# Transposes of x before its normalisation, convolution parameters in another buffer, and half a weight piece in the transposed-rows buffer

### What is the reference?

```python
def rms_norm(x, g, eps=1e-6):
    return x * lax.rsqrt(jnp.mean(x * x, axis=-1, keepdims=True) + eps) * g

def reference(x, ...):
    for i in range(2):
        mixer = diff_attention if i == 0 else conformer_conv
        x = x + mixer(rms_norm(x, mixer_norm), ...)
        x = x + hier_moe(rms_norm(x, ffn_norm[i]), ...)
    return x

def hier_moe(h, ...):                      # 4 groups of 8 experts
    g_prob = softmax(t @ w_rg + b_rg)      # best group of each token
    e_all = einsum('nd,gde->nge', t, w_re) + b_re
    # best two experts of that group; weights g_p * softmax of the two logits
    for e in range(32):
        hid = silu(t @ w_gate[e]) * (t @ w_up[e])
        y = y + combine[:, e:e + 1] * (hid @ w_down[e])
    return y
```

### What was edited?

- For attention and both expert phases x itself is transposed, in attention's case before its norm is known. In attention the row scale is applied where the projection leaves PSUM, in the router at the logits; the router's gain is multiplied into its weights once. `h`, which the gathers still read, is written by ScalarE.
- The first projection's weights come in two halves, with x's second row tile between them. The contraction is split over partitions in another order ("(c p)" for "(p c)").
- The convolution's parameter rows stand at the end of `scratch` instead of in `h`.
- The matrix products with zeros that opened the accumulators of the experts' output are gone; the first pair's product opens them.
- Once the logits are done, `hT` takes the first half of expert 6's gate piece, and the ring takes the other half.

```diff
-        conv["rows"] = h[:, 1, 0:4, :]
+        conv["rows"] = scratch[:, SCRATCH - BANK:].rearrange("q (a b) -> q a b", a=4)
 ...
+                    if isinstance(i, int) and e == SPLIT:          # SPLIT = 6
+                        sp.wait_ge(piece_used, at - RING + 1)
+                        sp.dma_start(ring[at % RING][:, 2048:], up_src(p["moe_w_gate"], l, e)[:, 2048:]).then_inc(
+                            arrived[at % RING], 16)
+                    if isinstance(i, int) and at == base + RING - 1:
+                        sp.wait_ge(M[l]["logits"], NT)
+                        sp.dma_start(hT[:].rearrange("q c k -> q (c k)"),
+                                     up_src(p["moe_w_gate"], l, SPLIT)[:, 0:2048]).then_inc(split_half_loaded, 16)
 ...
+            sp.dma_start(x[:, 0, :], x_in[0, 0:P, :]).then_inc(x_loaded[0], 16)
+            sp.dma_start(att["junk"][0:KC, :], p["attn_norm"]...).then_inc(first_gain_loaded, 16)
+            sp.dma_start(first[:, 0:4], chunks(IN_ORDER[0])[:, 0:4]).then_inc(first_half_loaded, 16)
+            sp.dma_start(x[:, 1, :], x_in[0, P:T, :]).then_inc(x_loaded[1], 16)
+            sp.dma_start(first[:, 4:KC], chunks(IN_ORDER[0])[:, 4:KC]).then_inc(arrived[ATT_BASE], 16)
 ...
+                sp.dma_start(norm_gain[:, 4 + l, :], p["ffn_norm"][l].rearrange("(c q) -> q c", c=KC),
+                             allow_slow_non_contiguous=True).then_inc(params_loaded, 16)
 ...
+            def turn_x(ph, t):
+                if ph == 0:
+                    pe.wait_ge(x_loaded[t], 16)
+                for half in range(2):
+                    if ph > 0:
+                        pe.wait_ge(x_ready[ph], 2 * t + half + 1)
+                    for j in range(4):
+                        mm = pe.transpose(psum[:, 4 + 2 * t + half, j * P:(j + 1) * P],
+                                          x[:, t, (4 * half + j) * P:(4 * half + j + 1) * P], ident)
+                    mm.then_inc(rows_turned[ph], 1)
 ...
     (attention, input projection)
+                        if n == 0 and c == KC // 2:
+                            turn_x(0, 1)
+                            has_arrived(pe, ATT_BASE)
     (attention, output product; the convolution's has turn_x(3, 0) at the same place)
+                        if (half, t, c) == (1, 1, 2):
+                            turn_x(1, 0)
 ...
     (convolution, before its first product)
-                keep_awake(4)
+                turn_rows(2)
                 ... the four transposes of the parameters
-                keep_awake(3)
-                turn_rows(2)
-                keep_awake(2, 3)
+                keep_awake(1, 3)
 ...
-                turn_rows(2 * l + 1, first_tile)
-                start_from_zero((2,))
-                logits(1)
-                start_from_zero((3,))
-                keep_awake(6)
+                logits(0, 0)
+                turn_x(ph, 1)
+                logits(0, 1)
+                for half in range(2):
+                    logits(1, half)
+                keep_awake(11)
 ...
-                keep_awake(3)
+                keep_awake(2)
+                pe.wait_ge(rows_ready[ph], 2)
 ...
     (ScalarE, norm)
+                    if ph % 2 == 1:
+                        act.wait_ge(rstd_ready[ph], t + 1)
+                        nc.scalar.activation(h[:, t].rearrange("q c k -> q k c"), ..., ACT.Copy,
+                                             scale=st["rstd"][:, t:t + 1]).then_inc(rows_ready[ph], 1)
     (ScalarE, projection out of PSUM)
-                    nc.scalar.activation(dst, psum[:, n % 2, :], ACT.Copy).then_inc(A["qkv_out"], 1)
+                    nc.scalar.activation(dst, psum[:, n % 2, :], ACT.Copy,
+                                         scale=st["rstd"][:, n % 2:n % 2 + 1]).then_inc(A["qkv_out"], 1)
 ...
     (VectorE, norm of the convolution)
-                    if ph == 2 and t == 1:
-                        dve.wait_ge(C["params_turned"], 1)
     (VectorE, join of a mixer's output and x)
-                    if t == 1:
-                        turned_in(ph, 0)
-                    normalise(ph, t)
-                turned_in(ph, 1)
+                    for half in range(2):
+                        dve.wait_ge(rows_turned[ph], 2 * t + half + 1)
+                        V.tensor_copy(hT[:, 4 * half:4 * half + 4, t * P:(t + 1) * P], ...)
+                    dve.wait_ge(rms_ready, NT * ph + t + 1)
+                    V.reciprocal(st["rstd"][:, t:t + 1], st["rms"][:, t:t + 1]).then_inc(rstd_ready[ph], 1)
     (VectorE, attention, after the heads of product 7)
+                        dve.wait_ge(params_loaded, 16 * PARAM_DMAS)
+                        for l in range(2):
+                            link(V.tensor_tensor(router_w[:, l], router_w[:, l],
+                                                 wide(norm_gain[:, 4 + l, :], 2, [P, KC, CHOICES]), ALU.mult))
     (VectorE, route)
+                for t in range(NT):
+                    ins = V.scalar_tensor_tensor(out=lg[:, t, :], in0=psum[:, 5, 64 * t:64 * t + CHOICES],
+                                                 scalar=st["rstd"][:, t:t + 1], in1=router_b[:, l, :], op0=ALU.mult,
+                                                 op1=ALU.add)
```

More of the change, by code:

```diff
@@ L216, in build @@
         hT_ready = [sem(f"hT_ready_{n}") for n in PHASES]
-        hT_other = [sem(f"hT_other_{n}") for n in PHASES]
+        hT_other = {2: sem("hT_other_conv")}
+        rstd_ready = {ph: sem(f"rstd_{PHASES[ph]}") for ph in (0, 1, 3)}
         first_gain_loaded = sem("first_gain_loaded")
+        first_gain_turned = sem("first_gain_turned")
+        first_half_loaded = sem("first_half_loaded")
+        split_half_loaded = sem("split_half_loaded")
         gains_loaded = sem("gains_loaded")
@@ L295, in load_moe, with step @@
                 load(base + 1, up_src(p["moe_w_up"], l, 0))
-                with sp.Fori(0, 5) as i:
+                def step(i, k):
+                    e, at = 6 * i + (k + 1), base + 2 + 3 * k
+                    if isinstance(i, int) and e == SPLIT:
+                        sp.wait_ge(piece_used, at - RING + 1)
+                        sp.dma_start(ring[at % RING][:, 2048:], up_src(p["moe_w_gate"], l, e)[:, 2048:]).then_inc(
+                            arrived[at % RING], 16)
+                    else:
+                        load(18 * i + at, up_src(p["moe_w_gate"], l, e), at % RING)
+                    if isinstance(i, int) and at == base + RING - 1:
+                        sp.wait_ge(M[l]["logits"], NT)
+                        sp.dma_start(hT[:].rearrange("q c k -> q (c k)"),
+                                     up_src(p["moe_w_gate"], l, SPLIT)[:, 0:2048]).then_inc(split_half_loaded, 16)
+                    load(18 * i + at + 1, down_src(l, 6 * i + k), (at + 1) % RING)
+                    load(18 * i + at + 2, up_src(p["moe_w_up"], l, e), (at + 2) % RING)
+                for k in range(6):
+                    step(0, k)
+                with sp.Fori(1, 5) as i:
                     for k in range(6):
[L298 to L301, removed]
+                        step(i, k)
                 at = base + 92
@@ L308, in _, with chunks @@
             sp.dma_start(con[:, 0:C_BEFORE], consts_in[:, 0:C_BEFORE]).then_inc(identity_loaded, 16)
[L309 to L311 removed]
+            sp.dma_start(x[:, 0, :], x_in[0, 0:P, :]).then_inc(x_loaded[0], 16)
+            sp.dma_start(att["junk"][0:KC, :], p["attn_norm"].rearrange("o (c q) -> (o c) q", c=KC)).then_inc(
                 first_gain_loaded, 16)
             w = p["diff_w_in"][0]
[L314 removed]
+            def chunks(n):
+                return w[:, n * 512:(n + 1) * 512].rearrange("(c p) f -> p c f", c=KC)
+            first = ring[ATT_BASE][:].rearrange("q (c f) -> q c f", c=KC)
+            sp.dma_start(first[:, 0:4], chunks(IN_ORDER[0])[:, 0:4]).then_inc(first_half_loaded, 16)
+            sp.dma_start(x[:, 1, :], x_in[0, P:T, :]).then_inc(x_loaded[1], 16)
+            sp.dma_start(first[:, 4:KC], chunks(IN_ORDER[0])[:, 4:KC]).then_inc(arrived[ATT_BASE], 16)
             sp.dma_start(con[:, C_BEFORE:], consts_in[:, C_BEFORE:]).then_inc(consts_loaded, 16)
             for n, name in enumerate(("diff_q_gain", "diff_k_gain")):
[L317 removed]
+                sp.dma_start(att["gains"][:, n, :], p[name][0].partition_broadcast(P)).then_inc(consts_loaded, 16)
             for n in range(1, 6):
[L319 removed]
+                load(ATT_BASE + n, chunks(IN_ORDER[n]))
             sp.dma_start(att["subln"], p["diff_subln"][0].partition_broadcast(P)).then_inc(lambda_params_loaded, 16)
@@ L354, in _, with turn_rows @@
         def _(pe):
-            def turn_rows(ph, between=None):
+            def turn_rows(ph):
                 for r in range(4):
                     t, half = r // 2, r % 2
-                    if r == 2 and between:
-                        between()
                     if half == 0:
@@ L452, in attention @@
                     if n < 2:
[L453 to L454 removed]
```

(62 more changed lines are left out.)

56 lines of the change are left out of this document (34 added, 22 removed).

### Where does the old version spend its time?

The page is one execution under the profiler, slowest core; times in us unless marked ns, Lnnn a source line. Parts: engine busy times, 40 slices in busy tenths (PEclk is TensorE's granted clock), DMA queues, the critical chain, the costliest instruction groups (busy, mean ns, idle before and its releaser), DMA issues.

```text
span 1225.2 us, 19277 instructions
## 1 busy us (share of the span) xinstructions
PE 1162.3 (95%) x8020; PEld 659.9 (54%) x8020; DVE 300.5 (25%) x776; ACT 261.2 (21%) x609; POOL 48.7 (4%) x51
## 2 busy tenths in 40 slices
PE   6998999999999999899989999999999999999898
PEld 3445557555555544444448855655555555544443
DVE  3455353111111111111128953411111111111111
ACT  2257420111111111111123661111111111111111
POOL 0000000020000000000002810000000000000000
PEclk9999999999999999999999999999999999999999
DMA  9893026999999999999999333599999999999996
GB/s 336 275 347 138 31 107 263 416 415 408 428 427 429 428 428 428 429 428 431 428 400 414 143 138 137 184 420 422 428 426 427 429 428 428 428 428 428 428 428 263
DMA packets 54595, 436.57 MB, mean 356 GB/s; under 512 B 16273, under 2 KB 16625, under 8 KB 29969
## 3 DMA queue, kind: packets, MB, share of 16 engines
q1 hardware_dynamic: 53296, 434.10, 85.7%
q10 hardware_dynamic: 576, 1.05, 0.2%
q0 software_dynamic: 672, 0.71, 0.2%
HBM read 434.79 MB, written 1.05 MB: 356 GB/s over the span
## 4 chain that ended last, share of the span: by engine, by line
PE 75%; DMA 20%; ACT 2%; DVE 1%; issue 1%; SPq 0%; ACTq 0%; DVEq 0%
PE psum L666 28%; DMA ring<-in_moe_w_up 19%; PE psum L697 13%; PE psum L708 8%; PE psum L462 6%; PE psum L543 5%; PE psum L482 2%; PE psum L653 2%; PE psum L588 2%; PE psum L676 2%; DMA ring<-in_diff_w_in 1%; PE psum L372 1%; PE psum L610 1%; PE psum L389 1%; PE psum L528 1%
## 5 line engine op out<-in xcount | busy, mean ns | idle before, releaser
L666 PE MATMUL psum<-ring,scratch 128*64 128x256 f32 x4096 | 476.5, 381 | 22.4 <-DMA ring<-in_moe_w_gate 13.7
L666 PEld LDWEIGHTS psum<-ring,scratch 128*64 128x64 f32 x4096 | 285.4, 137 | 192.1 <-issue 52.7
L697 PE MATMUL psum<-ring,scratch 128*64 128x512 f32 x1024 | 231.4, 593 | 9.7 <-DMA ring<-in_moe_w_down 8.1
L1442 DVE TENSOR_TENSOR scratch<-scratch,psum 128x256 f32<-128x256 f32 x64 | 38.5, 602 | 514.0 <-ACT scratch L1013 514.0
L697 PEld LDWEIGHTS psum<-ring,scratch 128*64 128x64 f32 x1024 | 73.0, 137 | 131.5 <-issue 122.0
L1024 ACT ACTIVATE scratch<-psum 64x512 f32<-64x512 f32 x128 | 75.7, 592 | 312.7 <-PE psum L697 311.2
L708 PE MATMUL psum<-scratch,router_w 128*128 128x512 f32 x256 | 118.4, 605 | 2.8 <-ACT scratch L1024 2.8
L462 PE MATMUL psum<-ring,hT 128*128 128x512 f32 x192 | 86.8, 604 | 0.9 <-DMA ring<-in_diff_w_in 0.9
L1017 ACT ACTIVATE scratch<-psum 128x256 f32<-128x256 f32 x64 | 24.6, 384 | 261.4 <-PE psum L676 261.4
L708 PEld LDWEIGHTS psum<-scratch,router_w 128*128 128x128 f32 x256 | 46.0, 189 | 62.0 <-issue 62.0
L1013 ACT ACTIVATE scratch<-psum 128x256 f32<-128x256 f32 x64 | 24.6, 384 | 189.2 <-PE psum L666 189.2
(11 more groups left out here) (187 smaller groups left out, 646.2 us busy)
## 6 DMA issues: line engine op xcount, KB each, us to landing
ring<-in_moe_w_gate SPq DMA_DIRECT2D x64, 2048.0 KB, 26.5
ring<-in_moe_w_up SPq DMA_DIRECT2D x64, 2048.0 KB, 27.8
ring<-in_moe_w_down SPq DMA_DIRECT2D x64, 2048.0 KB, 28.3
ring<-in_diff_w_in SPq DMA_DIRECT2D x6, 2048.0 KB, 19.6
ring<-in_conv_w_in SPq DMA_DIRECT2D x4, 2048.0 KB, 31.2
ring<-in_diff_w_out SPq DMA_DIRECT2D x2, 2048.0 KB, 16.1
ring<-in_conv_w_out SPq DMA_DIRECT2D x2, 2048.0 KB, 21.2
x<-in_x SPq DMA_DIRECT2D x2, 512.0 KB, 4.8
```

Of the source, the lines that this page charges most:

```text
L666: mm = pe.matmul(psum[hf * SLOTS:(hf + 1) * SLOTS, bank, col:col + 256], rows_in[:, c, :], w[:, c, hf * 256:(hf + 1) * 256], start=(c == 0 ...
L697: mm = pe.matmul(psum[hf * SLOTS:(hf + 1) * SLOTS, 5, :], moe["hidT"][:, f, :], w[:, f, hf * 512:(hf + 1) * 512], start=(f == 0), stop=(f ...
L1442: V.tensor_tensor(moe["hid"].rearrange("q c k -> q k c"), moe["silu"].rearrange("q (k c) -> q k c", c=FC), psum[:, bank, 256:512].rearrang ...
```

### What were the times without the change?

| | us |
|---|---|
| median of 3 runs (1222.34 to 1225.95) | 1222.57 |
| time of the profiled execution | 1227.01 |
| its span | 1225.2 |
| TensorE busy | 1162.3 (95%) |
| TensorE weight loads busy | 659.9 (54%) |
| VectorE busy | 300.5 (25%) |
| ScalarE busy | 261.2 (21%) |

### What was predicted before the run?

Weight transfers were taken to bound the middle of both expert phases, with all 16 DMA engines full. Terms 4.9 + 6 + 3.3 + 2.3 = 16.5 us off 1222.6 gave 1206.1, stated as 1206.5 us; range 1200 to 1214 us.

### Did it help?

The edit saved 0.58% of the run time.

| | before | after |
|---|---|---|
| median of 6 runs, us | 1223.28 (1221.66 to 1225.95) | 1216.62 (1214.67 to 1218.33) |
| ratio, 95% interval | 1 | 0.9942 (0.9927 to 0.9957) |
| time of the profiled execution, us | 1227.01 | 1216.83 |
| its span, us | 1225.2 | 1215.1 |
| TensorE / VectorE / ScalarE busy, us | 1162.3 / 300.5 / 261.2 | 1155.8 / 294.9 / 266.7 |

A forecast was written before the change was run, and what follows sets the result against it.

The forecast's parts named there:

- the half pieces: Both expert phases: 1 MB of weights fetched in each pause ends the phase 2.45 us earlier, 4.9 us for two.
- The way to the router: Last addition to x to router logits: square, root, scaling and transposes leave the chain; net 3 us per phase, 6 us.
- The start: First projection, held by its weights until 13.55, begins near 9; second tile's transposes cost about 1 us; 3.3 us stay.
- The convolution: Second scaling no longer waits for the parameter transposes until 642.17, but these now stand between; 2.3 us gained.
- The way to the other side: Late small parameter packets stall VectorE's router multiplication in mid-attention; 25 us stall gives 1231 us; chance of slower 0.03.

### Why was the prediction wrong?

The kernel became 7 us faster (9 us in the later comparison) where 16.5 us were forecast. **Main cause of the gain: the pause ahead of each expert phase**, from the last weight request before all nine buffers are full to the next one. It took 27.6 and 26.6 us (layer 0 and layer 1, means of two traces) and takes 21.1 us in both. **Main cause of the miss: the half pieces**, 4.9 us of the forecast.

**The half piece brought nothing.** In each pause the change fetches 1 MB, half of expert 6's gate piece, into a buffer that stands free. The prediction took the expert phase from 260 to 600 us (425 GB/s, 4.9 us for a 2 MB piece) for one stretch in which the transfers set the time, and concluded that bytes moved into the pause move the end one for one. But that stretch has two parts. The kernel before, each engine's busy time, granted clock, DMA share and GB/s:

```profile
260.00:455.00 195.00, 194.06 (x1541) 104.83 (x1539) 24.30 (x54) 29.50 (x61) 7.80 (x13) 1.00 1.01 423
455.00:600.00 145.00, 130.78 (x984) 68.88 (x982) 15.31 (x34) 19.29 (x40) 0.00 (x0) 1.00 1.01 428
```

The DMA engines are full in both, but TensorE is busy in 194.06 of 195 us of the first and waits for weights only in the second. For some 264 us behind the first weight request that follows the pause TensorE sets the times of the requests: the first 60 of layer 1 come at the same times behind the first one, within 0.3 us, in all eight traces (two of the kernel before, six of changed ones), with the half piece or without (in layer 0 the first 59, within 0.6 us). Only then do the streams part, when the pieces fetched ahead are used up. The 66th request of layer 1 comes at 290.7 us in the kernel before, at 291.4 to 292.9 us with the half piece at expert 6, at 290.5 us without it, and at 289.6 us with it at expert 12.

Whether the missing megabyte is still felt by then is decided early in the stream, where the DMA engines at times have no request to serve. Weight requests of SyncE in layer 1, the kernel before (its first request behind the pause is at 779.57 us):

```profile
811.56 0.33 SPq L276 DMA_DIRECT2D ring<-in_moe_w_up  x1
821.20 0.33 SPq L276 DMA_DIRECT2D ring<-in_moe_w_gate  x1
824.48 0.33 SPq L276 DMA_DIRECT2D ring<-in_moe_w_down  x1
...
841.39 0.33 SPq L276 DMA_DIRECT2D ring<-in_moe_w_up  x1
851.03 0.33 SPq L276 DMA_DIRECT2D ring<-in_moe_w_gate  x1
```

The kernel after (first request at 767.13 us); the second line is the remaining half of expert 6's gate piece:

```profile
799.11 0.33 SPq L279 DMA_DIRECT2D ring<-in_moe_w_up  x1
808.60 0.33 SPq L305 DMA_DIRECT2D ring<-in_moe_w_gate  x1
812.03 0.33 SPq L279 DMA_DIRECT2D ring<-in_moe_w_down  x1
...
828.94 0.33 SPq L279 DMA_DIRECT2D ring<-in_moe_w_up  x1
838.59 0.33 SPq L279 DMA_DIRECT2D ring<-in_moe_w_gate  x1
```

The last line of each is a request 71.46 us behind the first one (851.03 - 779.57, 838.59 - 767.13). An estimate shows what becomes of it. Let each piece take 4.9 us and begin when it is requested and the one before it is done. Then in the kernel before the engines have been idle for 0.4 us when that request comes; in the kernel after they idle 1.0 us after the half piece and 2.1 us ahead of that request. Both queues are empty at 71.46 us, so from there on both streams are the same: the reckoning puts the 38th piece at 189.06 us behind the first request in both. With the half piece missing from expert 12's gate instead, it comes to 186.46 us. The chip agrees in direction and order: without the half piece the kernel took 1214.5 us against 1215.6 us with it, and with it at expert 12 1209.4 us. With six expert steps written out as in that last kernel, but the half piece at expert 6, it took 1215.8 us, so the place of the half piece made the difference. Of the 2.6 us of the reckoning the stream got 1.8 and 1.5 us. A second limit decides nothing until the last moment at which it stands idle; whatever is taken off it ahead of that moment is lost.

The stream with the half piece at expert 6 was even 1.2 and 1.8 us longer than without it. In layer 1 the loss can be placed: it begins with the request at 71.46 us, ahead of which the reckoning has 2.1 us without a piece to fetch. From 72 to 78 us behind the first request the DMA engines moved, in a second trace of the changed kernel (first line) and in the kernel without the half piece (second line):

```profile
836.45:842.45 6.00, 6.00 (x48) 3.13 (x46) 0.00 (x0) 1.19 (x2) 0.00 (x0) 1.00 0.88 295
...
837.47:843.47 6.00, 6.00 (x48) 3.13 (x46) 0.00 (x0) 1.19 (x2) 0.00 (x0) 1.00 0.99 393
```

The first trace of the change has 371 GB/s there, the one with six steps written out 284, the kernel before 388. (393 - 295) GB/s x 6 us = 0.6 MB, 1.4 us at 428 GB/s, of the 2.4 us between these two streams. Why the engines moved less is not explained.

The Trainium skill, on its page "Perfetto Trace Analysis", section "Optimization Strategy", says that a kernel can have several regimes in which the most-contended engine changes over time. This trace agrees: TensorE sets the pace for some 264 us behind the first request (busy 194.06 of 195 us), the DMA engines from there (428 GB/s, TensorE busy 130.78 of 145 us).

**The way to the router: right, and too small.** The forecast was 3 us a layer for taking the norm out of the chain from the last addition to x to the router's logits, net of the first tile's transposes inside the output product. From the start of the second row tile's addition to the end of the logits the kernel took 8.8 us (754.33 to 763.17) and takes 4.6 us (746.06 to 750.66). (The prediction named the addition at 754.33 as the first tile's; that one starts at 740.60. The length of the way does not hang on it.) The whole pause took 25.1 us at full clock and takes 21.1 us now: 4.0 us, and 3.3 us net of the 0.7 us by which the stretch ahead of it grew. What was missed is the clock. TensorE idled 1.8 to 1.9 us in each pause of the kernel before, and in three of the four traced the granted clock fell (means of 0.88, 0.88 and 0.94) and the pause took up to 28.4 us; in the changed kernel it idles 0.2 us, and the clock stayed at 1.00 there. So the means differ by 6.5 and 5.6 us. This is where most of the measured gain comes from, and nearly half of it was not foreseen. Whether the clock stays up for the shorter idle time or for the larger number of matrix products whose results nobody reads was not tried apart; neither secures it, since it fell in one of twelve pauses of changed kernels, at the same 0.2 us of idle time. The Trainium skill, page "TensorE: Matmul & The Clock Gate", section "Part 1", says that the clock has only two levels, 1.2 and 2.4 GHz. The traces fit that: windows of 4 us read 0.50 or 1.00, and values between where a level changes.

**The start: right at its beginning, and half of it lost.** The first projection began at 8.8 to 9.0 us instead of 13.6 or 12.6 us, as forecast near 9; less about 1 us for the second tile's transposes that is 3.5 us, of which the prediction kept 3.3. But the weight buffer whose request stood at 113.98 and 111.25 us was requested at 110.3 to 110.9 us: 2.0 us on the means (112.6 and 110.6), where 3.3 were forecast. It was lost at once. The first eight products of the projection took 5.6 us in the kernel after (from 8.77 us on), 6.2 and 5.6 us in the two other traces; in the second trace of the kernel before they took 3.7 us:

```profile
12.64 3.67 PE L462 MATMUL psum<-ring,hT 128*128 128x512 f32 x8 [0.93 <-DMA ring<-in_diff_w_in]
```

The slower ones came 0.85 us apart (weight loads at 9.78, 10.63, 11.49 and 12.34 us) and the faster ones 0.43 us. The first trace of the kernel before lost 1.8 us in the same way in its first 48 products (22.7 against 20.8 us). The rows give a granted clock of 1.00 there in all of these traces, so what slowed the products is not shown. And the last request ahead of layer 0's pause differs by 0.8 us only. From the buffer's request to that one the mean grew by 1.3 us, 1.0 of it the transposes inside the output product, which the router's term already counts. In all of these traces (two of the kernel before, three of the changed one) but one TensorE's clock fell to half or near it (windows of 0.50 to 0.57) between 112 and 128 us; in the one where it did not, the second of the kernel before, that stretch was 2.6 us shorter than in the first. With a variation of that size the start's gain cannot be told to the microsecond from two and three traces.

**The convolution: 2.3 us forecast, 1.0 us on the means.** In the kernel after this stretch took 21.6 us with TensorE's clock at half for two windows of 4 us, 19.3 us with one window of 0.61, and 17.4 us, in the kernel with six expert steps written out, with no fall and 0.9 us less idle time ahead of it. (The stretch is that from the start of the last combining products of layer 0 to the first convolution gate leaving PSUM; 21.4 and 19.6 us before.) Busy time, granted clock, DMA share and GB/s of TensorE in windows of the first trace of the kernel after:

```profile
628.00:632.00 4.00, 0.48 (x2) 0.81 1.05 387
632.00:636.00 4.00, 4.00 (x19) 0.50 1.05 392
636.00:640.00 4.00, 4.00 (x11) 0.50 1.05 392
```

The prediction priced the waits and forgot the clock. Six matrix products whose results nobody reads, put into the gap ahead of the transposes, made the kernel 3.7 us slower, 2.8 us of it in this stretch in the traces: TensorE did not start them before the gap's end.

**The way to the other side did not occur.** Packets under 512 bytes grew from 16273 to 18264 and the last small load was issued at 64.70 instead of 63.45 us; the multiplication that waits for them ran at 76.38 us, 0.95 us long, with no idle time of VectorE ahead of it.

Terms together, forecast and on the means of the traces: half pieces -4.9 and +1.9, router with the 0.7 us ahead of it in layer 1 -6 and -11.4, start -3.3 and -0.8, convolution -2.3 and -1.0, and +1.1 us at the end, where traces of changed kernels differ among themselves by up to 2.1 us: -16.5 and -10.2. Without the half-piece term the forecast would have been 11.6 us, or 1211 us, still more than the 7 to 9 us of the comparisons: start and convolution were put too high as well, and the router's term, too low, made up for part of it by a clock that the prediction does not name.

### What carries over to other kernels?

Before a transfer is moved into a pause, list when each buffer behind the pause is requested and when the engines would be done with the one before; only bytes behind the last empty moment of that queue are worth taking out, and only if the compute engine later waits for the stream. A stretch's mean of 425 GB/s does not show this; windows of a few microseconds and the compute engine's idle time do. Where TensorE idles a few microseconds, price the clock as well as the wait, and take two traces of the same kernel before reading a difference of 2 us.

### What did the runs show of the hardware?

- Behind layer 0's expert phase TensorE starts nothing for 3.5 us in the changed kernel, even a product that waits for nobody ("3.54 <-issue"). With six more expert steps written out in the program it is 2.6 us, which ends when its input is there. In the kernel before such products start at once there, and a pause of 1.6 to 1.7 us comes later, between two transposes that nothing separates. What it is was not tried.
- The granted clock of the same kernel at the same place differs between executions: means of 1.00 and 0.88 in the pause of layer 1 of the kernel before, 25.1 against 28.2 us.
- At the start of attention eight products took 3.7 us in one trace and 5.6 to 6.2 us in others, at a granted clock that the rows give as 1.00.
- The 2 MB pieces stream at 428 GB/s in the saturated stretch, and a reckoning with a constant 4.9 us for each piece shows idle engines where the windows show them.
